# Half of a gated product moved to GpSimd, the mixing ahead of the next conv input, and gb's first half between ga's halves

## The chip, the cores and the metric

The kernel runs on the 8 cores of one Trainium2 chip. Each core computes one of the 8 batch elements with the same program; nothing is exchanged between cores. The metric is the device time in microseconds of the slowest core. Repeated runs of one kernel differ by a few tenths of a microsecond.

## The reference, cut to what matters

One mixer layer over 2048 latent tokens and 256 context tokens of width 1024. The normalised, modulated input goes through one projection into five parts: xa (input of a conv and a gated linear recurrence), ga (its gate), u and v (the spatial-gating part) and gb (the gate of that part).

```python
xa_x, ga_x, u_x, v_x, gb_x = split_proj(zx)
xc_x = short_conv(xa_x, conv_w[layer], conv_b[layer])
y_l, _, _ = rglru_bidir(xc_x, hf_c, hb_c, *lru_p)
y_s = chunk_sgu(gelu(u_x), gelu(v_x), ...)     # gelu(u) * (mix of normalised gelu(v) over 128 positions)
y = concatenate([y_l * silu(ga_x), y_s * silu(gb_x)])
x_new = x + g_x * (y @ w_out)
```

The recurrence of each direction needs two gates (sigmoids of 128x128 products of the conv output), `a = exp(..)`, `sqrt(1 - a*a)`, and a scan along the tokens. The product `gelu(u) * silu(gb)`, which the code calls gg, does not depend on the mixing, and it multiplies the mixing's result at the end.

## The kernel before, in words

Channels lie on the 128 partitions, tokens along the free dimension. A first stage (up to about 144 us) normalises and transposes the input, computes v for all tokens and xa for head 0. Then a loop over 8 heads of 128 channels follows (to about 443 us), then the output projection with the final norm (to the end). This case is about the loop over heads.

All five engines run programs written out by hand, in order, and wait for each other by counting semaphores. Per head h, each program issues in this order:

- **PE** (`pe_program`, L1046 to L1076): ga in two halves of 1024 tokens, gb's first half, then 12 gate products (`pe_gate`, L961) mixed with the two pieces of gb's second half and with u's two halves (`pe_half`, L931; a half of 1024 tokens is 16 matmuls). Then xa of head h+1, pieces 0 and 1 (`pe_xa`, L920, 16 matmuls of 388 columns each piece), the mixing of head h in two halves (`pe_mix`, L947), and xa piece 2 of head h+1.
- **ACT** (`act_program`, L568 to L600): Silu of ga's halves (L442) and of gb's first half (L436), gate activations (`act_gate`, L457) with gb's second half behind the fourth and u's halves (L428) behind the ninth and the twelfth; then exp (L467) and squared exp (L475) of both directions with the three conv taps of head h+1 (`act_tap`, L412) between and behind them, and two square roots (L482). Four table loads per head belong to this order.
- **DVE** (`dve_program`, L833 to L851): w of both directions (`dve_w`, L630), gg of both halves (`dve_gg`, L685), then `dve_mix` (L690, scale and bias on the mixed values, in PSUM) and `dve_fin` (L697, times gg, into V) of half 0 and the same of half 1. Then, for head h+1, the conv of three pieces (`dve_conv`, L617, three instructions each) and its cast to bf16 (`dve_cast`, L624); then u (`dve_u`, L636) and the scans (L643 to L650) of head h.
- **POOL** (`pool_program`, L356 to L377): issues the loads of the next weights as PE is through with the old ones, waits for gg of head h+1 (L374), and then computes, in halves, the sum of both directions (`pool_sum`, L391) and its product with silu(ga) (`pool_y`, L399) of head h.
- **SP** stores these products as spills (L274), and near the end loads weights and spills (L277 to L296).

PSUM is used as four pairs of banks of 1024 columns. Two lists, `HEAD_ALLOC` and `HEAD_FREE`, give the order in which PE takes pairs and in which readers release them; the n-th pair taken is the one released four places earlier, and PE waits for that release (`pe_free`, L885). In the kernel before, xa piece 2 takes the pair of the mixing's first half, so PE waits there for the first `dve_fin`. u's first half takes the pair of gate product 4, and gate product 3 that of gate product 0, each released by ACT.

The conv's second and third pieces on DVE wait for the taps, which ACT computes one head ahead. The first gate product of a head waits for `dve_cast`. `act_gb` waits until the product that read the buffer of silu(gb) last (`sp`) is done.

The last head has no next xa. After its last u matmul SP loads output weights over the projection's input (L277), on which PE's output stage waits; that stage later also waits for `v_y` (L1098), the last head's first product on DVE (L680), at the end of the chain u, scan, sum and product of `dve_u(14)` to `dve_scan7`.

Of the kernel before, what the change touches and what calls it, by code (L numbers as in the profile page):

```python
# [34 lines left out]
def build_nc():  # L35
# [33 lines left out]
    with contextlib.ExitStack() as es:  # L69
# [20 lines left out]
        with contextlib.ExitStack() as s1:  # L90
# [43 lines left out]
        d_yr = sem("d_yr")  # L134
        d_xr = [sem("d_xr%d" % i) for i in range(4)]
        d_out = [sem("d_out%d" % i) for i in range(4)]
        g_idz, g_ident, g_ones, g_negh, g_pad, g_rstd, g_vrs, g_ors, g_hs, g_y = [sem(n) for n in (
            "g_idz", "g_ident", "g_ones", "g_negh", "g_pad", "g_rstd", "g_vrs", "g_ors", "g_hs", "g_y")]
        a_cs, a_cast, a_e1, a_sp, a_ssq, a_xm, a_gv, a_tap, a_u, a_gb, a_ga, a_gate, a_a, a_a2, a_sq, a_pt, a_osq = [sem(n) for n in (
            "a_cs", "a_cast", "a_e1", "a_sp", "a_ssq", "a_xm", "a_gv", "a_tap", "a_u", "a_gb", "a_ga", "a_gate", "a_a", "a_a2", "a_sq", "a_pt", "a_osq")]  # L140
        v_cst, v_csb, v_cast, v_mod, v_gm, v_ms, v_xs, v_xm, v_gx, v_bt, v_bst, v_mv, v_ve, v_vh = [sem(n) for n in (
            "v_cst", "v_csb", "v_cast", "v_mod", "v_gm", "v_ms", "v_xs", "v_xm", "v_gx", "v_bt", "v_bst", "v_mv", "v_ve", "v_vh")]
        v_cv, v_xcb, v_w, v_u, v_h, v_hs, v_y, v_gg, v_mx, v_fin, v_og, v_pg, v_ox, v_oms, v_of = [sem(n) for n in (
            "v_cv", "v_xcb", "v_w", "v_u", "v_h", "v_hs", "v_y", "v_gg", "v_mx", "v_fin", "v_og", "v_pg", "v_ox", "v_oms", "v_of")]
        p_mk, p_mod, p_tr, p_v, p_gx, p_bt, p_xa, p_u, p_gb, p_ga, p_mix, p_gate, p_pt, p_o = [sem(n) for n in (
            "p_mk", "p_mod", "p_tr", "p_v", "p_gx", "p_bt", "p_xa", "p_u", "p_gb", "p_ga", "p_mix", "p_gate", "p_pt", "p_o")]

# [3 lines left out]
        def HEAD_ALLOC(h):  # L151
            g = [("g", h, j) for j in range(12)]
            ga, gb, u, mix = [[(n, h, i) for i in range(2)] for n in ("ga", "gb", "u", "mix")]
            a = [ga[0], ga[1], gb[0], g[0], g[1], gb[1], g[2], g[3], g[4], g[5],
                 g[6], g[7], u[0], g[8], g[9], g[10], u[1], g[11]]
            if h == 7:
                return a + mix
            return a + [("xa", h + 1, 0), ("xa", h + 1, 1)] + mix + [("xa", h + 1, 2)]

        def HEAD_FREE(h):  # L160
            g = [("g", h, j) for j in range(12)]
            ga, gb, u, mix = [[(n, h, i) for i in range(2)] for n in ("ga", "gb", "u", "mix")]
            a = [ga[0], ga[1], gb[0], g[0], g[1], g[2], g[3], gb[1], g[4], g[5],
                 g[6], g[7], g[8], u[0], g[9], g[10], g[11], u[1]] + mix
            if h == 7:
                return a
            return a + [("xa", h + 1, 0), ("xa", h + 1, 1), ("xa", h + 1, 2)]
# [143 lines left out]
        def pool_program(e):  # L311
            e.memset(ident, 0.0).then_inc(g_idz)
            e.wait_ge(g_idz, 1)
            e.affine_select(out=ident, in_=ident, pattern=[[-1, 128]], compare_op=ALU.not_equal,
                            fill=1.0, base=0, channel_multiplier=1).then_inc(g_ident)
            e.memset(ones_b, 1.0).then_inc(g_ones)
            e.memset(der[:, Q_NEGH:Q_NEGH + 1], -0.5).then_inc(g_negh)
            xm3 = k3(xmT[:], XP)
            e.memset(xm3[:, :, 0:1], 0.0).then_inc(g_pad)
            e.memset(xm3[:, :, 1 + C:X0], 0.0).then_inc(g_pad)  # L320
            e.memset(xm3[:, :, X0 + T:XP], 0.0).then_inc(g_pad)
            e.wait_ge(g_negh, 1)
# [24 lines left out]
            pool_vrs(e, 15)
            e.wait_ge(p_xa, 3)
            load_slice(e, 0, 128, d_rx)
            e.wait_ge(p_ga, 2)  # L350
            load_slice(e, 3, 1024 + 128, d_rga)
            e.wait_ge(p_gb, 2)
            load_slice(e, 2, 4096 + 128, d_rgb)
            e.wait_ge(p_u, 2)
            load_slice(e, 1, 2048 + 128, d_ru)
            for h in range(7):  # L356
                if h < 6:
                    e.wait_ge(p_gate, 12 * (h + 1))
                    load_wg(e, h + 2)
                    e.wait_ge(p_xa, 3 * (h + 2))  # L360
                    load_slice(e, 0, (h + 2) * 128, d_rx)
                    e.wait_ge(p_ga, 2 * (h + 2))
                    load_slice(e, 3, 1024 + (h + 2) * 128, d_rga)
                if h == 1:
                    e.dma_start(out=k3(W16[:, 4096:8192], 1024), in_=woutv[:, 8:12, :]).then_inc(d_wob[0], 16)
                if 2 <= h <= 4:
                    k0 = (12, 0, 4)[h - 2]
                    e.dma_start(out=k3(wo16_d[:, (h - 2) * 4096:(h - 1) * 4096], 1024), in_=woutv[:, k0:k0 + 4, :]).then_inc(d_wc[h - 2], 16)
                if h < 6:
                    e.wait_ge(p_gb, 2 * (h + 2))  # L370
                    load_slice(e, 2, 4096 + (h + 2) * 128, d_rgb)
                    e.wait_ge(p_u, 2 * (h + 2))
                    load_slice(e, 1, 2048 + (h + 2) * 128, d_ru)
                e.wait_ge(v_gg, 2 * h + 4)  # L374
                for i in range(2):
                    pool_sum(e, h, i)
                    pool_y(e, h, i)  # L377
            for tg in range(16):
                so = 64 + (tg % 4) * 4
                e.wait_ge(v_oms, tg + 1)  # L380
                e.tensor_tensor(out=st3[:, so + 2:so + 3], in0=st3[:, so + 1:so + 2], in1=der[:, Q_NEGH:Q_NEGH + 1], op=ALU.pow).then_inc(g_ors)
# [48 lines left out]
        def act_gb(e, h, i):  # L430
            e.wait_ge(p_gb, 2 * h + i + 1)
            if h == 0:
                e.wait_ge(p_v, 16)
            else:
                e.wait_ge(v_gg, 2 * h + i - 1)
            e.activation(out=sp[:, i * 1024:(i + 1) * 1024], in_=pslice(fpair("gb", h, i), 1024), func=AF.Silu).then_inc(a_gb)  # L436

        def act_ga(e, h, i):
# [85 lines left out]
        def act_program(e):  # L524
# [42 lines left out]
            e.wait_ge(p_tr, 18)  # L567
            for h in range(8):  # L568
                act_ga(e, h, 0)
                act_ga(e, h, 1)  # L570
                act_gb(e, h, 0)
                act_gate(e, h, 1, 0, 0)
                act_gate(e, h, 1, 0, 1)
                act_gate(e, h, 1, 0, 2)
# [104 lines left out]
            e.wait_ge(a_ga, 16)  # L679
            e.tensor_tensor(out=yh, in0=ti2[:, c0:c1], in1=yh, op=ALU.mult).then_inc(v_y)  # L680

        def dve_gg(e, h, i):
            e.wait_ge(a_gb, 2 * h + i + 1)
            e.wait_ge(a_u, 2 * h + i + 1)
            e.tensor_tensor(out=gub[:, i * 1024:(i + 1) * 1024], in0=gub[:, i * 1024:(i + 1) * 1024], in1=sp[:, i * 1024:(i + 1) * 1024], op=ALU.mult).then_inc(v_gg)  # L685

        def dve_mix(e, h, i):
            f = pslice(fpair("mix", h, i), 1024).rearrange("p (n c) -> p n c", c=128)
# [4 lines left out]
        def dve_fin(e, h, i):  # L693
            f = pslice(fpair("mix", h, i), 1024)
            e.wait_ge(v_mx, 2 * h + i + 1)
            e.wait_ge(v_gg, 2 * h + i + 1)
            e.tensor_tensor(out=V[:, h * T + i * 1024:h * T + (i + 1) * 1024], in0=f, in1=gub[:, i * 1024:(i + 1) * 1024], op=ALU.mult).then_inc(v_fin)  # L697

        def dve_bn(e, n):
# [57 lines left out]
        def dve_program(e):  # L757
# [75 lines left out]
            for h in range(8):  # L833
                s = 2 * h
                dve_w(e, s)
                dve_w(e, s + 1)
                dve_gg(e, h, 0)
                dve_gg(e, h, 1)
                dve_mix(e, h, 0)
                dve_fin(e, h, 0)  # L840
                dve_mix(e, h, 1)
                dve_fin(e, h, 1)
                if h < 7:
                    dve_conv(e, h + 1, 0)
# [156 lines left out]
        def pe_program(e):  # L1001
# [43 lines left out]
            i.then_inc(p_gx)  # L1045
            for h in range(8):  # L1046
                pe_ga(e, h, 0)
                pe_ga(e, h, 1)
                pe_gb(e, h, 0)
                pe_gate(e, h, 0)  # L1050
                pe_gate(e, h, 1)
                pe_half(e, "gb", h, 1, 0, 2, d_rgb)
# [12 lines left out]
                pe_half(e, "u", h, 1, 0, 1, d_ru)  # L1065
                pe_gate(e, h, 11)
                pe_half(e, "u", h, 1, 1, 1, d_ru).then_inc(p_u)
                if h < 7:
                    pe_xa(e, h + 1, 0)
                    pe_xa(e, h + 1, 1)  # L1070
                if h == 0:
                    e.wait_ge(v_vh, 16)
                pe_mix(e, h, 0)
                pe_mix(e, h, 1)
                if h < 7:
                    pe_xa(e, h + 1, 2)  # L1076
            sgu = [8, 9, 10, 11, 12, 13, 14]
            lru = [0, 1, 2, 3, 4, 5, 6, 7]
            e.wait_ge(d_wob[0], 16)
# [77 lines left out]
```

## Time and profile before

| what | value |
|---|---|
| median of 3 runs | 572.17 us (571.61 to 572.26) |
| the profiled execution's own time | 569.89 us |
| span of its slowest core (core 4) | 568.4 us |
| spans of the 8 cores | 566.0 to 568.4 us |
| busy of the span: PE, DVE, ACT, POOL | 84%, 80%, 68%, 24% |
| mean granted TensorE clock, core 4 | 0.964 |

Times in the rows are microseconds from the start of the span of core 4. The profiled execution took 1.5 us more than its span. In the slices of the page, DVE and ACT are both at 9 tenths or more over most of the loop over heads, and the end is PE's.

### The profile page before, as it was taken

How to read it: one execution, taken by the hardware profiler on the slowest of the kernel's cores; microseconds unless marked ns; L12 is line 12 of the kernel's file. 1: busy time of each engine (PE TensorE's matmuls, PEld its weight loads, DVE VectorE, ACT ScalarE, POOL GpSimd, SP SyncE). 2: the span in 40 equal slices, each digit the busy share in tenths (PEclk: the TensorE clock that was granted, in tenths of full speed). 3: DMA queues.
4: the chain of work that ended last, by engine and by line, in shares of the span. 5: the costliest groups of instructions: out<-in, count | busy, mean ns of one | idle time of the engine just before them, and what ended most of it. 6: DMA issues, size and time to landing. Idle time of an engine off the chain costs nothing.

```text
span 568.4 us, 7679 instructions; the slowest of 8 cores (566.0 to 568.4 us)
## 1 busy us (share of the span) xinstructions
PE 477.1 (84%) x2456; PEld 235.9 (41%) x2498; DVE 453.6 (80%) x455; ACT 386.0 (68%) x391; POOL 135.3 (24%) x135
## 2 busy tenths in 40 slices
PE   0136995998998998889989989979898899999992
PEld 0133554554444444344444443434443344444441
DVE  1234797687446999999999999999999978778784
ACT  2446775543389999989899899999898960212211
POOL 0001352221101117117145062071150320100101
PEclk9997898999998999998999999989999899999997
DMA  8999899520323432924844828716200692566642
GB/s 236 324 336 310 235 166 192 77 21 1 37 20 28 38 29 51 125 29 65 87 45 71 106 39 98 77 42 58 25 37 1 198 334 97 186 193 203 196 149 111
DMA packets 56199, 66.38 MB, mean 117 GB/s; under 512 B 40416, under 2 KB 40416, under 8 KB 54752
## 3 DMA queue, kind: packets, MB, share of 16 engines
q0 software_dynamic: 40800, 15.99, 27.5%
q1 hardware_dynamic: 15360, 49.89, 26.6%
q8 instruction: 21, 0.34, 0.3%
q14 instruction: 18, 0.15, 0.1%
HBM read 70.33 MB, written 14.68 MB: 150 GB/s over the span
## 4 chain that ended last, share of the span: by engine, by line
PE 65%; DVE 16%; issue 8%; DMA 6%; ACT 4%; DVEq 0%; SPq 0%; POOLq 0%; POOL 0%; ACTq 0%
PE ps L931 22%; PE ps L977 19%; PE ps L920 8%; PE ps L910 8%; DMA V<-ada_w 5%; PE ps L961 5%; DVE xc L617 5%; PE ps L990 2%; DVE ps L690 2%; DVE ti L630 2%; ACT ti L457 2%; DMA xmT<-wo 1%; DVE st L704 1%; DVE gub L685 1%; DVE V L697 1%
## 5 line engine op out<-in xcount | busy, mean ns | idle before, releaser
L931 PE MATMUL ps<-xmT,wr 128*128 128x512 bf16 x752 | 172.5, 378 | 5.2 <-ACT ti L457 4.2
L931 PEld LDWEIGHTS ps<-xmT,wr 128*128 128x128 bf16 x768 | 73.6, 97 | 94.8 <-issue 9.9
L920 PE MATMUL ps<-xmT,wr 128*128 128x388 bf16 x384 | 72.2, 348 | 19.2 <-DVE V L697 19.2
L617 DVE SCALAR_TENSOR_TENSOR xc<-ps,par,xc 128x770 f32<-128x770 f32 x72 | 72.1, 1017 | 5.0
L910 PE MATMUL ps<-W,xmT 128*128 128x512 bf16 x248 | 60.9, 403 | 11.2 <-ACT W L510 8.6
L306 POOL DMA_DIRECT2D wr<-w_in x32 | 31.6, 987 | 159.6 <-PE ps L931 148.0
L920 PEld LDWEIGHTS ps<-xmT,wr 128*128 128x128 bf16 x384 | 38.9, 102 | 50.1 <-issue 26.5
L630 DVE SCALAR_TENSOR_TENSOR ti<-ti,xc 128x2307 f32<-128x2307 f32 x16 | 40.2, 2548 | 11.1 <-ACT ti L457 11.1
L391 POOL TENSOR_TENSOR ti<-ti 128x1024 f32<-128x1024 f32 x14 | 33.1, 2365 | 57.2 <-DVE gub L685 57.2
L910 PEld LDWEIGHTS ps<-W,xmT 128*128 128x128 bf16 x256 | 26.2, 103 | 43.2 <-issue 18.4
L961 PE MATMUL ps<-xcb,wg 128*128 128x512 bf16 (+1 forms) x153 | 39.9, 357 | 5.0 <-ACT W L436 2.8
L636 DVE TENSOR_TENSOR ti<-ti,tr 128x2307 f32<-128x2307 f32 x16 | 40.4, 2562 | 3.8 <-ACT tr L482 3.8
L457 ACT ACTIVATE tr<-ps,der 128x1024 f32<-128x1024 f32 (+1 forms) x48 | 40.5, 909 | 0.0
L457 ACT ACTIVATE ti<-ps,der 128x1024 f32<-128x1024 f32 (+1 forms) x48 | 39.8, 911 | 0.0
L607 ACT ACTIVATE gub<-tr 128x1024 f32<-128x1024 f32 x8 | 8.5, 1057 | 45.9 <-DVE tr L874 45.9
L475 ACT ACTIVATE tr<-tr,der 128x2307 f32<-128x2307 f32 x16 | 37.0, 2312 | 1.5
L977 PE MATMUL ps<-xmT,V 128*128 128x512 bf16 x119 | 34.9, 392 | 3.1 <-DMA xmT<-wo 2.5
L467 ACT ACTIVATE a<-tr,der 128x2307 f32<-128x2307 f32 x16 | 36.9, 2306 | 0.1
L645 DVE TENSOR_TENSOR_SCAN ti<-a,ti 128x2048 f32<-128x2048 f32 x8 | 35.9, 4484 | 0.8
L420 ACT ACTIVATE gv<-ps 128x1024 f32<-128x1024 f32 x16 | 16.4, 1025 | 27.2 <-PE ps L910 27.0
L482 ACT ACTIVATE tr<-tr 128x2307 f32<-128x2307 f32 x16 | 33.3, 2120 | 0.1
L977 PE MATMUL ps<-xmT 128*128 128x512 bf16 x128 | 32.8, 379 | 0.0
(109 smaller groups left out, 745.4 us busy)
## 6 DMA issues: line engine op xcount, KB each, us to landing
V<-ada_w SPq DMA_DIRECT2D x8, 1024.0 KB, 14.2
xin<-x SPq DMA_DIRECT2D x16, 512.0 KB, 12.6
wr<-w_in POOLq DMA_DIRECT2D x32, 256.0 KB, 6.2
out<-tr SPq DMA_DIRECT2D x16, 512.0 KB, 3.6
V<-w_in SPq DMA_DIRECT2D x4, 1024.0 KB, 14.0
gub<-x SPq DMA_DIRECT2D x8, 512.0 KB, 4.6
a<-x SPq DMA_DIRECT2D x8, 512.0 KB, 4.8
yspill<-ystg SPq DMA_DIRECT2D x12, 256.0 KB, 2.0
```

The source lines that it names most:

```text
L457: e.activation(out=dst[:, c0:c1], in_=pslice(fpair("g", h, j), c1 - c0), func=AF.Tanh, scale=0.5, bias=der[:, hbo + col:hbo + col + 1]).th ...
L467: e.activation(out=a[:, 0:NV], in_=tr[:, 0:NV], func=AF.Exp, scale=der[:, Q_CH + col:Q_CH + col + 1], bias=der[:, Q_CH + col:Q_CH + col + ...
L475: e.activation(out=tr[:, 0:NV], in_=tr[:, 0:NV], func=AF.Exp, scale=der[:, Q_CL + col:Q_CL + col + 1], bias=der[:, Q_CL + col:Q_CL + col + ...
L617: e.scalar_tensor_tensor(out=xcp, in0=src[:, :, tp:tp + 385], scalar=par[:, P_CW + h * 4 + tp:P_CW + h * 4 + tp + 1], in1=xcp, op0=ALU.mul ...
L630: e.scalar_tensor_tensor(out=ti[:, 0:NV], in0=ti[:, 0:NV], scalar=1.0, in1=xc[:, 0:NV], op0=ALU.add, op1=ALU.mult).then_inc(v_w)
L636: e.tensor_tensor(out=ti[:, 0:NV], in0=ti[:, 0:NV], in1=trs[s % 2][:, 0:NV], op=ALU.mult).then_inc(v_u)
L645: e.tensor_tensor_scan(out=ti[:, XO:NV], data0=a[:, XO:NV], data1=ti[:, XO:NV], initial=ti[:, C - 1:C], op0=ALU.mult, op1=ALU.add).then_in ...
L910: i = e.matmul(pslice(c + hf * 512, 512), lhsT=xmT[:, k * XP + o:k * XP + o + 128], rhs=W16[:, k * 1024 + hf * 512:k * 1024 + (hf + 1) * 5 ...
L920: m = e.matmul(pslice(c + b * 512, 388), lhsT=wr[:, k * 128:(k + 1) * 128], rhs=xmT[:, k * XP + o:k * XP + o + 388], start=(k == 0), stop= ...
L931: m = e.matmul(pslice(c + b * 512, 512), lhsT=wr[:, slot * 1024 + k * 128:slot * 1024 + (k + 1) * 128], rhs=xmT[:, k * XP + o:k * XP + o + ...
L961: m = e.matmul(pslice(c + q0 - c0, q1 - q0), lhsT=wg2[:, wo:wo + 128], rhs=xcb[:, q0:q1], start=True, stop=True)
L977: m = e.matmul(pslice(c + hf * 512, 512), lhsT=lt, rhs=wo[:, hf * 512:(hf + 1) * 512], start=(first and kc == kcs[0]), stop=(last and kc = ...
```

## The change

GpSimd computes the first half of gg (`pool_gg`), DVE the second. POOL's wait for gg of head h+1 becomes a wait for w of head h+1, followed by `pool_gg(h + 1)` and then the sums of head h. DVE does both halves of the mix ahead of both halves of fin. PE does the mixing ahead of all three xa pieces, and gb's first half between ga's two halves; ACT follows in that. The PSUM lists follow: the mixing takes the pairs of gate products 9 and 10, xa piece 0 that of gate product 11, xa piece 1 that of u's second half, and xa piece 2 still that of the mixing's first half.

```diff
@@ HEAD_ALLOC, HEAD_FREE
-            a = [ga[0], ga[1], gb[0], g[0], g[1], gb[1], g[2], g[3], g[4], g[5],
+            a = [ga[0], gb[0], ga[1], g[0], g[1], gb[1], g[2], g[3], g[4], g[5],
...
-            return a + [("xa", h + 1, 0), ("xa", h + 1, 1)] + mix + [("xa", h + 1, 2)]
+            return a + mix + [("xa", h + 1, i) for i in range(3)]
...
-            a = [ga[0], ga[1], gb[0], g[0], g[1], g[2], g[3], gb[1], g[4], g[5],
+            a = [ga[0], gb[0], ga[1], g[0], g[1], g[2], g[3], gb[1], g[4], g[5],
@@ pool_program
             load_slice(e, 1, 2048 + 128, d_ru)
+            pool_gg(e, 0)
             for h in range(7):
...
                     load_slice(e, 1, 2048 + (h + 2) * 128, d_ru)
-                e.wait_ge(v_gg, 2 * h + 4)
+                e.wait_ge(v_w, 2 * h + 4)
+                pool_gg(e, h + 1)
                 for i in range(2):
                     pool_sum(e, h, i)
                     pool_y(e, h, i)
@@ act_gb
-                e.wait_ge(v_gg, 2 * h + i - 1)
+                e.wait_ge((g_gg, v_gg)[i], h)
@@ act_program
                 act_ga(e, h, 0)
+                act_gb(e, h, 0)
                 act_ga(e, h, 1)
-                act_gb(e, h, 0)
@@ the product gg
-        def dve_gg(e, h, i):
-            e.wait_ge(a_gb, 2 * h + i + 1)
-            e.wait_ge(a_u, 2 * h + i + 1)
-            e.tensor_tensor(out=gub[:, i * 1024:(i + 1) * 1024], in0=gub[:, i * 1024:(i + 1) * 1024], in1=sp[:, i * 1024:(i + 1) * 1024], op=ALU.mult).then_inc(v_gg)
+        def pool_gg(e, h):
+            e.wait_ge(a_gb, 2 * h + 1)
+            e.wait_ge(a_u, 2 * h + 1)
+            e.tensor_tensor(out=gub[:, 0:1024], in0=gub[:, 0:1024], in1=sp[:, 0:1024], op=ALU.mult).then_inc(g_gg)
+
+        def dve_gg(e, h):
+            e.wait_ge(a_gb, 2 * h + 2)
+            e.wait_ge(a_u, 2 * h + 2)
+            e.tensor_tensor(out=gub[:, 1024:2048], in0=gub[:, 1024:2048], in1=sp[:, 1024:2048], op=ALU.mult).then_inc(v_gg)
@@ dve_fin
-            e.wait_ge(v_gg, 2 * h + i + 1)
+            e.wait_ge((g_gg, v_gg)[i], h + 1)
@@ dve_program
-                dve_gg(e, h, 0)
-                dve_gg(e, h, 1)
+                dve_gg(e, h)
                 dve_mix(e, h, 0)
+                dve_mix(e, h, 1)
                 dve_fin(e, h, 0)
-                dve_mix(e, h, 1)
                 dve_fin(e, h, 1)
@@ pe_program
                 pe_ga(e, h, 0)
+                pe_gb(e, h, 0)
                 pe_ga(e, h, 1)
-                pe_gb(e, h, 0)
...
-                if h < 7:
-                    pe_xa(e, h + 1, 0)
-                    pe_xa(e, h + 1, 1)
                 if h == 0:
                     e.wait_ge(v_vh, 16)
                 pe_mix(e, h, 0)
                 pe_mix(e, h, 1)
                 if h < 7:
-                    pe_xa(e, h + 1, 2)
+                    for i in range(3):
+                        pe_xa(e, h + 1, i)
```

## Rows read from the trace of the kernel before

**Rows 1.** Spans and granted clock of the cores: the slowest core.

```profile
core 4: 568.4 us, clock 0.964
```

**Rows 2.** Windows, head 1: length, busy of PE, PEld, DVE, ACT, POOL, clock, DMA share, GB/s.

```profile
183.40:222.40 39.00, 35.29 (x185) 17.22 (x187) 37.30 (x24) 36.37 (x32) 11.52 (x8) 1.00 0.32 35
```

**Rows 3.** Timeline of DVE, heads 6 and 7: start, length, line, operation, idle before.

```profile
407.97 2.35 DVE L685 TENSOR_TENSOR gub<-gub,W 128x1024 f32<-128x1024 f32 x2
410.24 1.29 DVE L690 SCALAR_TENSOR_TENSOR ps<-ps,par,Bt 128x1024 f32<-128x1024 f32 x1
411.70 1.23 DVE L697 TENSOR_TENSOR V<-ps,gub 128x1024 bf16<-128x1024 f32 x1 [0.17 <-DVE ps L690]
...
415.44 3.26 DVE L617 SCALAR_TENSOR_TENSOR xc<-ps,par,xc 128x770 f32<-128x770 f32 x3
...
446.72 2.36 DVE L685 TENSOR_TENSOR gub<-gub,W 128x1024 f32<-128x1024 f32 x2
```

**Rows 4.** Timeline of ACT: first exp table load, head 2, last exp table load.

```profile
171.39 1.28 ACT L467 ACT_TABLE_LOAD   x1
...
210.61 1.28 ACT L467 ACT_TABLE_LOAD   x1
...
232.47 1.03 ACT L436 ACTIVATE W<-ps 128x1024 f32<-128x1024 f32 x1
...
243.29 1.28 ACT L428 ACT_TABLE_LOAD   x1 [1.29 <-PE ps L931]
...
248.94 1.28 ACT L467 ACT_TABLE_LOAD   x1
...
260.36 1.96 ACT L412 ACTIVATE xc<-ps,par 128x770 f32<-128x770 f32 x2
...
443.92 1.28 ACT L467 ACT_TABLE_LOAD   x1
```

**Rows 5.** Waits of ACT from 171.3 to 443.9: who for whom, us in total, times, longest.

```profile
ACT L428 <- PE ps L931: 9.0, 7, 1.3
ACT W L436 <- PE ps L931: 5.2, 11, 0.9
```

**Rows 6.** Timeline of PE, heads 1, 2 and 5.

```profile
218.20 2.80 PE L920 MATMUL ps<-xmT,wr 128*128 128x388 bf16 x16 [2.62 <-DVE V L697]
221.05 10.31 PE L931 MATMUL ps<-xmT,wr 128*128 128x512 bf16 x47
...
239.43 1.89 PE L931 MATMUL ps<-xmT,wr 128*128 128x512 bf16 x8 [0.52 <-ACT ti L457]
...
373.88 4.47 PE L920 MATMUL ps<-xmT,wr 128*128 128x388 bf16 x16 [3.04 <-DVE V L697]
```

**Rows 7.** Windows over that last xa piece; columns as in rows 2.

```profile
373.80:378.30 4.50, 4.42 (x16) 2.23 (x18) 4.19 (x4) 4.35 (x3) 4.31 (x2) 0.62 0.15 58
```

**Rows 8.** The line of POOL's sums: durations in ns, min/median/max.

```profile
L391 POOL TENSOR_TENSOR ti<-ti x14: 2349/2364/2383, 215.1 to 453.8; 128x1024 f32<-128x1024 f32 x14
```

**Rows 9.** Timelines of POOL and DVE where they meet; durations of one DVE line.

```profile
268.87 1.97 POOL L306 DMA_DIRECT2D wr<-w_in  x1 [3.83 <-PE ps L931]
...
269.00 1.37 DVE L624 CAST xcb<-xc 128x2307 bf16<-128x2307 f32 x1 [0.17 <-DVE xc L617]
...
456.37 2.00 POOL L399 TENSOR_TENSOR ystg<-ti,ystg 128x1024 bf16<-128x1024 f32 x1 [0.20 <-POOL ti L391]
...
458.07 2.71 DVE L636 TENSOR_TENSOR ti<-ti,tr 128x2307 f32<-128x2307 f32 x1 [3.80 <-ACT tr L482]
...
L636 DVE TENSOR_TENSOR ti<-ti,tr x16: 2536/2554/2715, 192.3 to 466.1; 128x2307 f32<-128x2307 f32 x16
```

**Rows 10.** Timelines of PE and DVE behind the last head.

```profile
449.56 1.01 PE L977 MATMUL ps<-xmT,V 128*128 128x512 bf16 x2 [2.50 <-DMA xmT<-wo]
...
473.46 1.22 DVE L680 TENSOR_TENSOR ystg<-ti,ystg 128x1024 bf16<-128x1024 f32 x1 [0.17 <-DVE ti L673]
...
474.16 1.04 PE L977 MATMUL ps<-xmT,V 128*128 128x512 bf16 x4
```

More of the change, by code:

```diff
@@ L136, in build_nc @@
         d_out = [sem("d_out%d" % i) for i in range(4)]
-        g_idz, g_ident, g_ones, g_negh, g_pad, g_rstd, g_vrs, g_ors, g_hs, g_y = [sem(n) for n in (
-            "g_idz", "g_ident", "g_ones", "g_negh", "g_pad", "g_rstd", "g_vrs", "g_ors", "g_hs", "g_y")]
+        g_idz, g_ident, g_ones, g_negh, g_pad, g_rstd, g_vrs, g_ors, g_hs, g_y, g_gg = [sem(n) for n in (
+            "g_idz", "g_ident", "g_ones", "g_negh", "g_pad", "g_rstd", "g_vrs", "g_ors", "g_hs", "g_y", "g_gg")]
         a_cs, a_cast, a_e1, a_sp, a_ssq, a_xm, a_gv, a_tap, a_u, a_gb, a_ga, a_gate, a_a, a_a2, a_sq, a_pt, a_osq = [sem(n) for n in (
@@ L142, in build_nc @@
             "v_cst", "v_csb", "v_cast", "v_mod", "v_gm", "v_ms", "v_xs", "v_xm", "v_gx", "v_bt", "v_bst", "v_mv", "v_ve", "v_vh")]
-        v_cv, v_xcb, v_w, v_u, v_h, v_hs, v_y, v_gg, v_mx, v_fin, v_og, v_pg, v_ox, v_oms, v_of = [sem(n) for n in (
-            "v_cv", "v_xcb", "v_w", "v_u", "v_h", "v_hs", "v_y", "v_gg", "v_mx", "v_fin", "v_og", "v_pg", "v_ox", "v_oms", "v_of")]
+        v_cv, v_xcb, v_w, v_u, v_h, v_hs, v_y, v_mx, v_fin, v_gg, v_og, v_pg, v_ox, v_oms, v_of = [sem(n) for n in (
+            "v_cv", "v_xcb", "v_w", "v_u", "v_h", "v_hs", "v_y", "v_mx", "v_fin", "v_gg", "v_og", "v_pg", "v_ox", "v_oms", "v_of")]
         p_mk, p_mod, p_tr, p_v, p_gx, p_bt, p_xa, p_u, p_gb, p_ga, p_mix, p_gate, p_pt, p_o = [sem(n) for n in (
```

## The prediction, made blind

> **What bounds the kernel now.** I read the spans first: the slowest core needs 568.4 us at a clock near full [rows 1], and all cores lie within half a per cent, so one core speaks for all. The profiled execution took 569.89 us in all, 2.28 below the median of 572.17; I work out differences on the former and set them against the latter. Then the windows by head: in a head of 39.0 us PE is busy 35.3, DVE 37.3, ACT 36.4 and POOL 11.5 [rows 2]. Three engines within 10% of the period: the reader should see that relieving one uncovers the next at once, and must ask for each of them how short its own loop can get.
>
> DVE's timeline: from one gg to the next are 446.72 - 407.97 = 38.75 us, and between them stand only the 0.17 pauses behind an instruction on which the next depends [rows 3]. DVE paces such a head.
>
> ACT's timeline: seven periods from the first to the last exp table load take 443.92 - 171.39 = 272.53 us, 38.93 on average; the period that ends at 248.94 took 38.33 [rows 4]. ACT's waits tell the two apart. The third Silu from PSUM (gb's first half, after ga's two) starts in that short head without a wait, at 232.47 [rows 4]; in four of the seven it waits for PE (11 waits of that line in rows 5, of which gb's second half has one in each head). The wait at the first u half is 1.29 us in each head, 9.0 in seven [rows 4, 5], and it is a circle: u's first half takes the PSUM pair of gate product 4, so PE starts it only once ACT has released that (PE's 0.52 us wait for a gate activation at 239.43 [rows 6]), and ACT then waits for those 16 matmuls. **So 38.33 us is the floor of ACT and PE together**, with ACT never late for anything else.
>
> PE's timeline: ahead of xa piece 2 it idles for the first fin, 2.6 to 3.0 us a head; behind that idle time the 16 matmuls take 2.80 us, or 4.47 [rows 6] with the granted clock at 0.62 of full over their window, that is, at 1.2 GHz for most of it and 2.4 behind [rows 7]. Four of the seven are of the slow kind, and those delay the third Silu.
>
> **The change, part by part.** *DVE.* One gg goes: two start to start take 410.24 - 407.97 = 2.27, so 1.13. With both mixes first, no instruction depends on the one just ahead: two gg last 2.35 but hand over after 2.27, an overlap of 0.08, so a mix costs 1.29 - 0.08 = 1.21 and a fin 1.23 - 0.08 = 1.15; four take 4.72 in place of 415.44 - 410.24 = 5.20 [rows 3]. Saved: 0.48. DVE's own period becomes 38.75 - 1.13 - 0.48 = 37.14 us, under ACT's floor. So DVE will start waiting, for the tap of conv piece 1, some 1.2 us per head.
>
> *The loop across the engines.* What decides whether the third Silu still waits runs over two heads: second tap done on ACT, conv piece 1 to the end of w on DVE, fin of half 0, xa piece 2, three halves on PE, third Silu, ACT up to the next second tap. Its terms: DVE from conv piece 1 (415.44 + 3.26 = 418.70) to the end of w (446.72) 28.02; one gg, two mixes, one fin 1.13 + 2.42 + 1.23 = 4.78 [rows 3]; xa piece 2 from 218.20 to 221.05, 2.85; three halves 10.31 [rows 6]; ACT from 232.47 to the end of the second tap, 260.36 + 1.96 / 2 = 261.34, 28.87 [rows 4]; three handovers between engines, an estimate of 0.5 from the 0.17 and 0.20 pauses of rows 3 and 9. Sum 75.33, or 37.67 per head, below 38.33: the third Silu no longer waits. With xa piece 2 at the low clock (4.47 in place of 2.80, 1.67 more) it is 77.00, or 38.50: 0.17 above the floor. PE, busy 35.3 of then 38.3, will still idle by some 2 us ahead of xa piece 2, so the clock can still fall there; with the idle time somewhat shorter than now, I take two of seven heads, 0.3 us, with 0 and 1.2 as ends.
>
> So the heads give 7 x (38.93 - 38.33) = 4.2 us, less 0.3.
>
> *The mixing ahead of xa on PE* takes pairs that ACT released ahead of u's last activation and costs PE nothing; xa pieces 0 and 1 come by 16 small matmuls (0.9 us) later, and their taps, which stand behind exp and squared exp on ACT, do not notice. Without this move, mixing would reach DVE about when two gg end, and the saved gg would become a wait.
>
> *gb's first half between ga's.* The sum of the three halves is the same on PE and ACT. The load of the next ga weights, on POOL's queue, is released by 10.31 / 3 = 3.4 us later, and behind it wait the gb load, whose own release comes later still, and four loads of output weights, needed only behind the heads; the weights that land are used a head later. SP's queue is not passed by anything. The wait in `act_gb` for POOL's product is for that of the head before, long done.
>
> *gg's first half on POOL.* The nearest row is its sum of two arrays of the same shape: 2.36 us [rows 8]. It starts behind the wait for w: earliest a handover (0.2) after it, latest when DVE's own gg has ended (1.22). I take the late end, because POOL and DVE hold each other up in the trace: a DMA issue of POOL took 1.97 around a cast on DVE, and `dve_u`, 2.55 as median, took 2.71 where POOL's last product ran into it [rows 9]. Then POOL is done 1.22 + 2.36 + 0.2 = 3.78 after w, and DVE wants it at 1.13 + 2.42 = 3.55: fin 0.2 later, 0.1 per head in the loop, which has that slack. The two mixes are the cover; without them 2.4 would be open. The Trainium skill, "SBUF — State Buffer", section "Who interferes with whom", has it that a DVE instruction with two SBUF inputs and a GpSimd one that reads SBUF exclude each other for a whole instruction, whoever issues first; by that the late start is the case, and the sum stays.
>
> *POOL's sums* behind it, 2 x (2.36 + 0.20 + 2.00) = 9.1 us [rows 8, 9], start 3.78 after w in place of 2.35 + 0.2, 1.2 later. Up to head 5 only SP's spills wait for them, with time to spare. Those of head 6 end at 458.37 now, in the last `dve_u(14)` chain [rows 9]. In the loop above the second tap ends 261.34 - 248.94 = 12.40 behind the exp table load, so the next exp table load comes 38.33 - 12.40 = 25.93 behind a tap, and w ends a handover and 28.02, 28.19, behind it: 2.26 after the table load, where it is 446.72 - 443.92 = 2.80 now [rows 3, 4]. So the sums end later by 1.2 less 0.5, 0.7 deeper into that chain. That chain ends in the product done at 473.46 + 1.22 = 474.68, and PE's first matmul that needs it, the last of four at 474.16, stood 3 x 10.31 / 48 later (three halves are 48 matmuls), at 474.80 [rows 6, 10]: 0.12 of slack. So between 0 and 0.6 us is lost here; I take 0.3.
>
> *The end.* PE's output stage starts on a load that u's last matmul releases, waiting 2.50 us [rows 10]; all that shifts with the heads. Sum: 4.2 - 0.3 - 0.3 = 3.6 us: **568.6**.
>
> **The rivals.** *DVE is all that counts*: then the heads gain 7 x (38.93 - 37.14) = 12.5 us: 559.6. For it: rows 3. Against it: the 1.29 us circle is in each head, and the 38.33 period had no other wait of note. 0.06.
>
> *Nothing is gained*: POOL's product reaches fin 1 us late in place of 0.2 and each xa piece 2 runs at the low clock: (77.00 + 0.8) / 2 = 38.9, the present mean, so 572.2, 571 to 573.2. For it: slow starts behind idle time are the more frequent kind now. Against it: both must come together. 0.16.
>
> *Slower: POOL comes first.* If gg on POOL starts ahead of gg on DVE, the latter begins 0.2 + 2.36 = 2.56 after w, and DVE's period is 28.02 + 2.56 + 1.13 + 4.72 + 3.26 = 39.69: 7 x 0.76 = 5.3 us lost, 577.5. It decides from the point at which DVE's gg is not ready within 0.2 us after w. Against it: gg stands right behind w in DVE's program, and its last input, u's second half, is done by 443.92 where w ends at 446.72 [rows 3, 4]; DVE gains 0.5 on ACT, and 2.3 are left. For it: how the two engines start is shown in rows 9 for other pairs alone. The Trainium skill, "Perfetto Trace Analysis", section "Optimizing Scalar/DVE Operations", warns that offloading between these two might not help, as they share a read port. 0.14.
>
> **How the numbers follow.** A measurement of this kernel tells about 0.2% (1.1 us) from no change. The forecast has 0.64; its own range is 567.4 to 570.2: from 4.2 gained, with run scatter of some half a microsecond, to 4.2 - 1.2 - 0.6 = 2.4. The range of 8 in 10 takes in the case of no gain and leaves out the other two (0.20): 567.0 to 573.2. Faster 0.64 + 0.06 = 0.70, same 0.16, slower 0.14.
>
> **What would show it.** Exp table loads 38.3 to 38.5 apart; no wait at the third Silu, and 1.29 still at u; DVE idle 1 to 1.3 us a head for the tap of conv piece 1; gg on POOL of about 2.36 starting about 1.2 after w; PE idle some 2 us ahead of xa piece 2; `dve_u(14)` at about 3 us. Wrong would be: periods of 37.2 (DVE alone counted), DVE's gg of 3.5 or a wait of that length ahead of it, a wait of fin for POOL above 0.5, or another wait in ACT's gates that closes the gap.

## The result, and the profile after

Six runs of each kernel: 568.90 us in place of 572.21 as median, a ratio of 0.995 (95% interval 0.9936 to 0.9963), so 2.9 us or 0.5% faster by the ratio. 568.6 was forecast. One run of the kernel before (650.39 us) counts as slow and is left out of the ratio, and in the experiments below one half of a chip often ran at a lower granted clock than the other, whatever the kernel, so that they are given by the mean span of the cores on undisturbed halves, over all timed runs, against the kernel before on the same chip.

The slowest core of the profiled execution, and ACT's timeline on it (start, length, line, operation, idle before; ACT's Silu of ga is L444 here, that of gb L438, u L430, the exp table load L469):

```profile
core 5: 567.7 us, clock 0.967
...
171.36 1.28 ACT L469 ACT_TABLE_LOAD   x1
...
210.48 1.28 ACT L469 ACT_TABLE_LOAD   x1
...
232.33 1.03 ACT L444 ACTIVATE ystg<-ps 128x1024 bf16<-128x1024 f32 x1
...
243.15 1.28 ACT L430 ACT_TABLE_LOAD   x1 [1.29 <-PE ps L937]
...
248.81 1.28 ACT L469 ACT_TABLE_LOAD   x1
...
271.08 1.02 ACT L444 ACTIVATE ystg<-ps 128x1024 bf16<-128x1024 f32 x1 [0.31 <-PE ps L937]
...
275.94 1.03 ACT L438 ACTIVATE W<-ps 128x1024 f32<-128x1024 f32 x1 [0.45 <-PE ps L937]
...
287.74 1.28 ACT L469 ACT_TABLE_LOAD   x1
...
441.67 1.28 ACT L469 ACT_TABLE_LOAD   x1
```

Seven periods take 441.67 - 171.36 = 270.31 us where they took 272.53 [rows 4]. The one that ends at 248.81 is 38.33 long, the floor of the prediction to the hundredth, with no wait at the third Silu (232.33) and the 1.29 at u as before. The next one, to 287.74, is 38.93: its third Silu waits 0.31, and gb's second half 0.45 where it waits 0.26 in the short heads. The seven are 39.12, 38.33, 38.93, 38.33, 38.33, 38.33 and 38.94.

Why some are longer stands in PE's timeline: xa piece 2 in the heads that end at 287.74 and 326.07.

```profile
256.10 4.13 PE L926 MATMUL ps<-xmT,wr 128*128 128x388 bf16 x16 [2.33 <-DVE V L704]
...
294.45 2.80 PE L926 MATMUL ps<-xmT,wr 128*128 128x388 bf16 x16 [1.74 <-DVE V L704]
```

Behind 2.33 us of idle time the 16 matmuls took 4.13 (granted clock 0.66 of full over the 3.9 us from 256.1, so mostly 1.2 GHz), behind 1.74 us 2.80. [Rows 6] had 2.6 to 3.0 of idle time. Over the eight cores of this execution, the 19 periods longer than 38.4 are exactly those in which xa piece 2 took more than 4 us; idle times of 2.33 that were followed by 2.8 us of matmuls left the period at 38.33.

DVE and POOL around w, in the same head, and DVE's waits for ACT over the heads:

```profile
246.15 5.01 DVE L632 SCALAR_TENSOR_TENSOR ti<-ti,xc 128x2307 f32<-128x2307 f32 x2
251.07 1.22 DVE L692 TENSOR_TENSOR gub<-gub,W 128x1024 f32<-128x1024 f32 x1
252.21 2.48 DVE L697 SCALAR_TENSOR_TENSOR ps<-ps,par,Bt 128x1024 f32<-128x1024 f32 x2
254.62 2.35 DVE L704 TENSOR_TENSOR V<-ps,gub 128x1024 bf16<-128x1024 f32 x2
256.89 3.25 DVE L619 SCALAR_TENSOR_TENSOR xc<-ps,par,xc 128x770 f32<-128x770 f32 x3
261.29 1.02 DVE L619 SCALAR_TENSOR_TENSOR xc<-ps,par,xc 128x770 f32<-128x770 f32 x1 [1.14 <-ACT xc L414]
...
251.43 3.09 POOL L687 TENSOR_TENSOR gub<-gub,W 128x1024 f32<-128x1024 f32 x1 [2.11 <-DVE ti L632]
...
DVE xc L619 <- ACT xc L414: 9.1, 7, 1.9
```

From gg to the first conv DVE needs 256.89 - 251.07 = 5.82 us; it was 415.44 - 407.97 = 7.47 [rows 3], 1.65 more; 1.13 + 0.48 had been worked out. The freed time appears where it was expected, as a wait for the second tap, 1.14 in a short head. POOL's product begins 0.27 after w's end (251.16), shows 3.09 us and ends at 254.52, and fin begins at 254.62 with no wait.

The end of the heads differs by core. Core 0, whose last head was short (DVE's last chain, PE's first matmul that needs it, POOL's last product of head 6):

```profile
454.94 3.04 DVE L638 TENSOR_TENSOR ti<-ti,tr 128x2307 f32<-128x2307 f32 x1 [5.98 <-ACT tr L484]
...
470.64 1.23 DVE L682 TENSOR_TENSOR ystg<-ti,ystg 128x1024 bf16<-128x1024 f32 x1 [0.17 <-DVE ti L675]
...
472.01 0.38 PE L983 MATMUL ps<-xmT,V 128*128 128x512 bf16 x1 [0.85 <-DVE ystg L682]
...
453.56 2.00 POOL L401 TENSOR_TENSOR ystg<-ti,ystg 128x1024 bf16<-128x1024 f32 x1 [0.20 <-POOL ti L393]
```

`dve_u(14)` meets POOL's product deeper than before and takes 3.04 (2.71 in [rows 9]); PE waits 0.85 for the end of its chain.

**Where the time went.** Over the eight cores of the two profiled executions, the seven periods average 272.75 before and 269.90 after: 2.85 gained. From the last head's first exp to the end it is 123.34 and 123.92: 0.58 lost. All that lies ahead of the first exp table load, where the change only moves gb in head 0, took 0.9 more in the second execution, so the two spans differ by less than the medians.

In head 0 POOL's product went first, as the durations have it. Ahead of it DVE waits for u, and both products are released together (DVE's row of that head, then POOL's):

```profile
171.44 3.62 DVE L692 TENSOR_TENSOR gub<-gub,W 128x1024 f32<-128x1024 f32 x1 [6.75 <-ACT gub L430]
...
171.60 2.37 POOL L687 TENSOR_TENSOR gub<-gub,W 128x1024 f32<-128x1024 f32 x1
```

POOL's product takes 2.37, as it does alone, and DVE's 3.62 in place of 1.22, although its row starts 0.16 earlier: the price of 2.4 that the slower rival worked with, paid once.

### The profile page after: what moved, and what is told of

Its sections match the earlier page's. It is cut to its first block, busy times and chain, and to the rows that moved or that the text cites. A ratio compares the mean times of both kernels' runs of the same rounds, so it can differ in the third digit from the quotient of the medians.

```text
span 567.7 us, 7721 instructions; the slowest of 8 cores (563.3 to 567.7 us)
## 1 busy us (share of the span) xinstructions
PE 478.3 (84%) x2498; PEld 234.3 (41%) x2498; DVE 445.3 (78%) x447; ACT 385.7 (68%) x391; POOL 155.6 (27%) x143
## 4 chain that ended last, share of the span: by engine, by line
PE 39%; DVE 19%; issue 18%; DMA 9%; ACT 8%; POOL 3%; SPq 2%; DVEq 0%; POOLq 0%; ACTq 0%
PE ps L983 19%; PE ps L937 8%; DMA V<-ada_w 5%; DVE xc L619 5%; DVE ti L632 4%; PE ps L916 4%; PE ps L926 4%; POOL gub L687 3%; DMA xin<-x 3%; DVE ti L638 2%; PE ps L967 2%; ACT a L469 2%; DVE st L711 2%; DMA xmT<-wo 1%; ACT xc L414 1%
## 5 line engine op out<-in xcount | busy, mean ns | idle before, releaser
L937 PE MATMUL ps<-xmT,wr 128*128 128x512 bf16 x768 | 174.9, 378 | 5.7 <-ACT ti L459 4.2
L926 PE MATMUL ps<-xmT,wr 128*128 128x388 bf16 x384 | 70.7, 343 | 15.2 <-DVE V L704 15.2
L306 POOL DMA_DIRECT2D wr<-w_in x32 | 28.3, 883 | 155.2 <-PE ps L937 146.1
L632 DVE SCALAR_TENSOR_TENSOR ti<-ti,xc 128x2307 f32<-128x2307 f32 x16 | 40.2, 2548 | 11.1 <-ACT ti L459 11.1
L983 PE MATMUL ps<-xmT,V 128*128 128x512 bf16 x128 | 36.8, 395 | 3.5 <-DMA xmT<-wo 3.5
L459 ACT ACTIVATE ti<-ps,der 128x1024 f32<-128x1024 f32 (+1 forms) x48 | 39.8, 912 | 0.0
L469 ACT ACTIVATE a<-tr,der 128x2307 f32<-128x2307 f32 x16 | 36.9, 2305 | 0.1
L383 POOL TENSOR_TENSOR st<-st,der 128x1 f32<-128x1 f32 x16 | 8.8, 548 | 98.7 <-DVE st L886 98.7
L687 POOL TENSOR_TENSOR gub<-gub,W 128x1024 f32<-128x1024 f32 x8 | 24.0, 3002 | 38.7 <-DVE ti L632 38.6
```

Source lines behind the costliest of these rows:

```text
L459: e.activation(out=dst[:, c0:c1], in_=pslice(fpair("g", h, j), c1 - c0), func=AF.Tanh, scale=0.5, bias=der[:, hbo + col:hbo + col + 1]).th ...
L469: e.activation(out=a[:, 0:NV], in_=tr[:, 0:NV], func=AF.Exp, scale=der[:, Q_CH + col:Q_CH + col + 1], bias=der[:, Q_CH + col:Q_CH + col + ...
L632: e.scalar_tensor_tensor(out=ti[:, 0:NV], in0=ti[:, 0:NV], scalar=1.0, in1=xc[:, 0:NV], op0=ALU.add, op1=ALU.mult).then_inc(v_w)
L687: e.tensor_tensor(out=gub[:, 0:1024], in0=gub[:, 0:1024], in1=sp[:, 0:1024], op=ALU.mult).then_inc(g_gg)
L926: m = e.matmul(pslice(c + b * 512, 388), lhsT=wr[:, k * 128:(k + 1) * 128], rhs=xmT[:, k * XP + o:k * XP + o + 388], start=(k == 0), stop= ...
L937: m = e.matmul(pslice(c + b * 512, 512), lhsT=wr[:, slot * 1024 + k * 128:slot * 1024 + (k + 1) * 128], rhs=xmT[:, k * XP + o:k * XP + o + ...
```

## The experiments

Mean span over the undisturbed halves in us, with 95% intervals; periods are the distances of the exp table loads in the profiles.

| kernel | mean span | less than before, same chip | periods |
|---|---|---|---|
| before, first chip | 567.97 +- 0.18 | | |
| a, product and DVE's order only | 579.15 +- 1.19 | -11.18 | 38.5 to 42.0 |
| b, mixing ahead only | 566.46 +- 0.25 | 1.51 | 38.3 to 39.8 |
| c, gb behind ga again | 565.80 +- 0.24 | 2.17 | 38.33, three of 38.9 to 39.1 |
| d, 12 matmuls added | 564.09 +- 0.55 | 3.88 | 38.32 to 38.36, all |
| before, second chip | 567.54 +- 0.18 | | |
| e, early table load | 563.93 +- 0.31 | 3.61 | 38.16, two of 38.9 |
| f, before with early table load | 566.95 +- 0.38 | 0.59 | 38.2 to 40.6 |
| g, DVE's product behind the mixes | 565.28 +- 0.35 | 2.26 | 38.33, one to three of 38.9 to 39.1 |
| i, one fin twice | 565.21 +- 0.22 | 2.33 | 38.33, two or three of 38.9 to 39.2 |
| before, third chip | 567.70 +- 0.20 | | |
| j, the changed kernel | 565.27 +- 0.22 | 2.43 | 38.33, two or three of 38.9 to 39.1 |
| h, added matmuls and early load | 562.52 +- 0.54 | 5.18 | 38.15 to 38.18, all |
| k, mix and fin in turn | 565.88 +- 0.27 | 1.82 | 38.33, two to four of 38.4 to 39.5 |

**a: only the product on GpSimd and DVE's order.**

```diff
-            return a + mix + [("xa", h + 1, i) for i in range(3)]
+            return a + [("xa", h + 1, 0), ("xa", h + 1, 1)] + mix + [("xa", h + 1, 2)]
...
                 pe_ga(e, h, 0)
-                pe_gb(e, h, 0)
                 pe_ga(e, h, 1)
+                pe_gb(e, h, 0)
...
+                if h < 7:
+                    pe_xa(e, h + 1, 0)
+                    pe_xa(e, h + 1, 1)
...
                 pe_mix(e, h, 0)
                 pe_mix(e, h, 1)
                 if h < 7:
-                    for i in range(3):
-                        pe_xa(e, h + 1, i)
+                    pe_xa(e, h + 1, 2)
```

(ACT's order and the lists follow PE's as in the kernel before.)

> Only the product on GpSimd and the new order of mix and fin on DVE; PE does xa pieces 0 and 1 ahead of the mixing and gb's first half behind ga's, as in the kernel before. Theory (the loop across engines, with ACT and PE's circle as floor): mixing is ready 5.3 us later, DVE waits for it some 1.4 us a head, fin comes later by as much, and the loop is (75.33 + 1.4) / 2 = 38.4 us with xa piece 2 at full clock and 39.2 with it at the low one: between 568.5 and 572, and DVE's wait for the mixing (4.1 us in the heads before) rises to some 10 us. Rival (the gain is DVE's freed time alone, the place of the mixing does not matter): the time of the changed kernel, 568.9 within 0.4, and no such wait.

Neither came: over all timed runs it is 11.2 us slower than the kernel before, its cores between 572.6 and 583.8. In the profiled execution two causes show. PE on core 6 (572.6), then DVE and its waits on core 4 (580.2):

```profile
297.50 4.47 PE L926 MATMUL ps<-xmT,wr 128*128 128x388 bf16 x16 [3.53 <-DVE V L704]
...
258.11 2.48 DVE L697 SCALAR_TENSOR_TENSOR ps<-ps,par,Bt 128x1024 f32<-128x1024 f32 x2 [3.33 <-PE ps L953]
...
DVE ps L697 <- PE ps L953: 11.2, 5, 3.3
```

The expected wait for the mixing is there (11.2 us), but the loop that decides is a shorter one that the expectation left out: xa piece 2, three halves, gates, u, xa pieces 0 and 1, mixing, two mixes and a fin on DVE, and xa piece 2 again. A second mix ahead of the first fin adds 1.2 us to it, PE idles 3.5 us, and the 16 matmuls run at the low clock in five of seven heads of core 6, whose periods are then 40.0 to 40.2. Core 6, 4.6 us over the mean of the kernel before, has this cause alone.

The other three cores (577.5 to 580.2) also show the slower rival of the prediction. PE, DVE and POOL on core 4, heads 0 and 1, and PE's next xa piece 2:

```profile
178.92 5.33 PE L926 MATMUL ps<-xmT,wr 128*128 128x388 bf16 x16 [3.53 <-DVE V L704]
...
211.77 5.94 DVE L692 TENSOR_TENSOR gub<-gub,W 128x1024 f32<-128x1024 f32 x1 [0.67 <-ACT gub L430]
...
211.93 2.38 POOL L687 TENSOR_TENSOR gub<-gub,W 128x1024 f32<-128x1024 f32 x1
214.24 2.38 POOL L393 TENSOR_TENSOR ti<-ti 128x1024 f32<-128x1024 f32 x1
...
221.49 4.81 PE L926 MATMUL ps<-xmT,wr 128*128 128x388 bf16 x16 [4.83 <-DVE V L704]
```

Behind an xa piece 2 of 5.33 us, DVE waits 0.67 for u, and its product takes 5.94 in place of 1.22: it is held through POOL's product and the sum behind it. The next xa piece 2 then waits 4.83. This happens twice on core 4 and once each on cores 5 and 7, with waits of 0.5 to 0.7, each time in the head behind an xa piece 2 of 5.33, which occurs nowhere else on the four cores; the period that follows is 41.5 to 42.0. How the 11.2 us divide between the two causes in the other executions is not shown. So this part alone loses; it pays only beside the other.

**b: only the mixing ahead of xa on PE**, that is, the first and the last part of the edit above the other way round, in the kernel before.

> Only the mixing ahead of xa on PE and its PSUM pairs; both halves of the product on DVE as before. Theory: DVE's own period of 38.75 stays, only its waits for the mixing go (0.38 in some heads): 571 to 571.7, a gain of 0.5 to 1.2 us. Rival (PE's order is what gained): 568.9 within 0.5.

1.51 us: a little over the theory's 1.2 and under the rival's 3. As expected, DVE's wait for the mixing (4.1 us over the heads of core 4 in the kernel before) is gone on core 4. PE's order alone brings 1.51 of the 2.17 us that all parts but gb's move gain on the same chip (c, next); the product on POOL and DVE's order add 0.66 +- 0.35.

**c: gb's first half behind ga's two again.** The edit is that of `act_program`, `pe_program` and the two lists alone.

> The changed kernel with gb's first half behind ga's two halves again on PE and ACT. Theory: this part costs and gains nothing: 568.9 within 0.4, exp table loads 38.3 to 39 apart as in the changed kernel. Rival (the new place of gb matters): over 569.7 or under 568.1.

2.17 us under the kernel before, where the changed kernel is 2.43 under it on another chip, with the same periods: this part does nothing that these intervals show.

c's profile also shows the slower rival at work in the heads, on core 2 alone (granted clock 0.881), beside core 0 of the same half (0.894). DVE's product on core 2, POOL's rows there, and DVE's product on core 0:

```profile
301.57 5.92 DVE L692 TENSOR_TENSOR gub<-gub,W 128x1024 f32<-128x1024 f32 x1 [2.45 <-ACT gub L430]
...
301.72 2.37 POOL L687 TENSOR_TENSOR gub<-gub,W 128x1024 f32<-128x1024 f32 x1
304.04 2.36 POOL L393 TENSOR_TENSOR ti<-ti 128x1024 f32<-128x1024 f32 x1
...
291.45 1.22 DVE L692 TENSOR_TENSOR gub<-gub,W 128x1024 f32<-128x1024 f32 x1
```

Where DVE reaches its product before u is done, both engines are released together, POOL goes first and DVE is held through POOL's product and the sum behind it: 4.7 us more, in six heads of core 2 in a row (5.92 to 6.21). Its span is 609.9, core 0's 585.7. On core 0 DVE's product waits for u once, by 0.15, and takes 1.22 in every head but the first. Core 2 has four xa pieces 2 of 5.17 to 5.33 us in these heads, as ahead of the held products of a, and its neighbours none over 3.4; what put it there was not tried.

**d: PE's idle time filled.** In xa piece 1 of heads 1 to 7:

```diff
                 o = 385 * (2 * i + b)
+                if h >= 1 and i == 1 and b == 1:
+                    for r in range(12):
+                        e.matmul(pslice(c + b * 512, 388), lhsT=wr[:, 0:128], rhs=xmT[:, o:o + 388], start=True, stop=True)
                 for k in range(8):
```

> The changed kernel with 12 matmuls of 388 columns added in xa piece 1, whose results the following matmuls overwrite, so that PE's idle time ahead of xa piece 2 falls from 2.3 to about 0.3 us. Theory (what the heads lack to 38.33 us is the low clock of xa piece 2, 0.6 to 0.8 us in each head that has it): all 16 matmuls of xa piece 2 take 2.8 us in every head, all exp table loads but the first are 38.33 apart, and the time falls by 1 to 2 us, to 567 to 568. Rival (the long heads have another cause, such as POOL's product or the tap): the matmuls may be fast, but heads of 38.9 remain and the time stays within 0.4 of 568.9.

The row of xa piece 2 on core 4, and ACT's waits over the heads:

```profile
293.28 2.79 PE L929 MATMUL ps<-xmT,wr 128*128 128x388 bf16 x16 [0.36 <-DVE V L704]
...
ACT L430 <- PE ps L940: 9.0, 7, 1.3
ACT W L438 <- PE ps L940: 1.8, 7, 0.3
```

As the theory has it, and further: the first period, which was to be excepted, is 38.32. No wait at the third Silu is left, and the longer heads of the changed kernel are shown to come from the low clock of xa piece 2.

**e: the Gelu table ahead of the wait at u.**

```diff
         def act_u(e, h, i):
+            if i == 0:
+                e.activation(out=st3[:, 80 + h:81 + h], in_=par[:, P_CW:P_CW + 1], func=AF.Gelu_apprx_tanh)
             e.wait_ge(p_u, 2 * h + i + 1)
```

> The changed kernel with a one-column Gelu on ACT ahead of the wait for u's first half, so that the table load stands beside that wait and not behind it. Theory (ACT and PE's circle at u is the floor of 38.33): u's first activation starts about 1.1 us earlier behind gate product 8, the floor falls to about 37.3, and DVE's 37.14 and the loop across engines (37.7, or 38.5 with the low clock) come next: periods of 37.5 to 38.5, 564 to 567. Rival (the floor is DVE's or the two-head loop's): periods stay at 38.3 and more, 568.9 within 0.5.

The floor fell, but by 0.17 us, not by 1.1. ACT and PE on core 4:

```profile
353.83 1.28 ACT L426 ACT_TABLE_LOAD   x1
355.12 0.20 ACT L426 ACTIVATE st<-par 128x1 f32<-128x1 f32 x1
355.23 1.00 ACT L432 ACTIVATE gub<-ps 128x1024 f32<-128x1024 f32 x1
356.14 2.48 ACT L461 ACTIVATE tr<-ps,der 128x1024 f32<-128x1024 f32 x3
359.54 1.02 ACT L432 ACTIVATE gub<-ps 128x1024 f32<-128x1024 f32 x1 [0.93 <-PE ps L939]
...
351.24 1.89 PE L939 MATMUL ps<-xmT,wr 128*128 128x512 bf16 x8 [0.52 <-ACT ti L461]
...
357.50 1.89 PE L939 MATMUL ps<-xmT,wr 128*128 128x512 bf16 x8
```

u's first half is activated early, and ACT then waits 0.93 us at u's second half: from the release of gate product 4's pair PE works without a pause until 359.39, the end of u (351.24 to 357.50 + 1.89, 8.15 us). The circle is that work, and the wait at u's first half was only where ACT met it.

**f: the same edit in the kernel before.**

> The kernel before with the same early Gelu. Theory: there DVE's own 38.75 is what most heads are held by, so ACT's shorter circle gains little: 570.5 to 572.2. Rival (ACT is the bound already in the kernel before): a gain as in the changed kernel, 2 to 5 us, 567 to 570.

0.59 us, within the theory's range: ACT is not what mainly holds the kernel before.

**g: DVE's product behind the two mixes.**

```diff
-                dve_gg(e, h)
                 dve_mix(e, h, 0)
                 dve_mix(e, h, 1)
+                dve_gg(e, h)
```

> The changed kernel with DVE's product behind the two mixes. POOL's product (3.09 us in the changed kernel, where it runs into DVE's product) then starts beside the mixes, with one input in SBUF each besides PSUM. Theory (the two exclude each other where both read two arrays from SBUF): POOL's product takes 2.36 to 2.45, DVE's product, which begins at its end, 1.22 to 1.5; the time stays within 0.4 of 568.9, as POOL was in time before fin anyway. Rival (a product on POOL is slower than a sum, or slower while DVE works at all): it stays at 3.1.

POOL and DVE on core 6:

```profile
329.32 2.37 POOL L687 TENSOR_TENSOR gub<-gub,W 128x1024 f32<-128x1024 f32 x1 [1.62 <-DVE ti L632]
331.65 3.34 POOL L393 TENSOR_TENSOR ti<-ti 128x1024 f32<-128x1024 f32 x1
...
331.35 1.42 DVE L692 TENSOR_TENSOR gub<-gub,W 128x1024 f32<-128x1024 f32 x1
```

POOL's product is 2.37 us beside the mixes; DVE's, which begins 0.34 before that one's end, takes 1.42 in place of 1.22; and POOL's sum, which runs into DVE's product, 3.34 in place of 2.36. Whichever comes second is stretched. The time does not change by anything that these intervals show (2.26 under the kernel before, against 2.43 for j on another chip), as expected.

**i: the second fin of heads 0 to 6 done twice**, 1.40 us more for DVE per head, worked out from a fin of 1.23 and a pause of 0.17 (`v_f2` is a new semaphore).

```diff
+            if i == 1 and h < 7:
+                e.tensor_tensor(out=V[...], in0=f, in1=gub[...], op=ALU.mult).then_inc(v_f2)
+                e.wait_ge(v_f2, h + 1)
             e.tensor_tensor(out=V[...], in0=f, in1=gub[...], op=ALU.mult).then_inc(v_fin)
```

> The changed kernel with the second fin done twice in heads 0 to 6, which adds 1.23 + 0.17 = 1.40 us to DVE per head. Theory (DVE has 1.2 us a head to spare, and waits that long for the tap of conv piece 1): the wait for the tap goes from 9 us in seven heads to about 0, DVE's period is 37.14 + 1.40 = 38.54, and the time rises by at most 2 us, to 569 to 571. Rival (DVE still sets the pace): 7 x 1.4 = 9.8 us more, 578.5.

It costs nothing that shows: 2.33 us under the kernel before, where the changed kernel is 2.43 under it on another chip (j). On core 6 the wait for the tap has shrunk from 9.1 us to this:

```profile
DVE xc L620 <- ACT xc L415: 0.3, 1, 0.3
```

DVE does not set the pace of the changed kernel.

**k: mix and fin in turn again**, with the product still on POOL.

```diff
                 dve_mix(e, h, 0)
+                dve_fin(e, h, 0)
                 dve_mix(e, h, 1)
-                dve_fin(e, h, 0)
                 dve_fin(e, h, 1)
```

> The changed kernel with DVE's old order of mix and fin (mix, fin, mix, fin). POOL's product ends 3.4 us after w, DVE wants it at 1.13 + 1.46 = 2.6. Theory (both mixes first are the cover of POOL's product, and DVE has 1.2 us to spare): fin waits for POOL about 0.8 us a head, DVE's own period becomes 37.14 + 0.48 + 0.8 = 38.4, the tap's wait goes to about 0, and the time stays within 0.8 of the changed kernel's. Rival (a wait of DVE for POOL goes straight into the time): 7 x 0.8 = 5.6 us more.

DVE's wait for POOL on core 4:

```profile
DVE V L704 <- POOL gub L687: 6.7, 6, 1.1
```

1.1 us in six heads, more than the 0.8 expected, and the kernel loses 0.6 us against j, its neighbour on the chip, not 5.6: the wait eats DVE's spare time, and the wait for the tap is down to 0.4 on that core.

**j and h: the changed kernel again, and both additions together** (edits of d and e).

> The changed kernel as it is, beside the next two on one chip, as the point of comparison: exp table loads 38.33 apart, with 0.6 to 0.8 us more in each head whose xa piece 2 runs at the low clock; 2.2 to 3.3 us under the kernel before.

> The changed kernel with the 12 added matmuls and with the early Gelu. Theory (the low clock and the circle of ACT and PE are two separate costs): every exp table load 38.16 apart, 267.1 us for the seven periods in place of 269.5 to 270.4, and about 3 us under the changed kernel, 5 to 6 under the one before. Rival (the added matmuls hold up PE once ACT's floor falls): periods of 38.33 and more remain, and it is no faster than with one of the two.

j repeats the result: a ratio of 0.9953 (0.9928 to 0.9978) to the kernel before. h is at 0.9901 (0.9876 to 0.9927), 5.2 us under the kernel before and 2.8 under j, with every period 38.15 to 38.18 on all eight cores. It beats both kernels; its output is the same, since the added matmuls are overwritten.

## Why the prediction was right, and where it missed

The mechanism held in the main: DVE's freed time is not the gain, since ACT and PE's circle takes over at 38.33 us. The nearness of 568.6 to 568.9 is partly luck: 3.6 us were forecast, the medians differ by 3.3, but the heads and the end, which the forecast is added up from, gave 2.85 - 0.58 = 2.27 between the two profiled executions.

- **DVE.** 1.65 us less between gg and conv, against 1.61 worked out; 1.14 of waiting for the tap, against 1.2. Experiment i spends that time without cost. The first rival (559.6) falls by this.
- **The floor of 38.33.** Right as a number, and d shows it in each head. What makes it was placed too narrowly: the text has ACT waiting for u's first 16 matmuls, and e moves that wait without shortening the circle by more than 0.17 us. By e it is PE's whole stretch up to the end of u.
- **The low clock: the step that was mis-sized.** It was priced at 0.17 us per head, by sharing what its 1.67 us add to the loop over two heads; with two heads, 0.3 us in all. Measured: three of seven heads on the slowest core (two or three on every core), 0.60 each in the two later ones and 0.79 in the first, 270.31 - 7 x 38.33 = 2.0 us. The delay of a single slow xa piece 2 is not shared between two heads: the third Silu starts 0.42 late at once (271.08 - 232.33 is 38.75), gb's second half then waits 0.19 more, which the loop of the prediction leaves out, and only the head after it has the slack.
- **POOL's product.** Forecast to start when DVE's product ends, 1.22 after w, and to take 2.36; it starts 0.27 after w and shows 3.09, which includes being held. It ends at 3.36, and fin, forecast 0.2 late, does not wait. The Trainium skill, "SBUF — State Buffer", section "Who interferes with whom", was cited for whoever issues first holding the other; g agrees in both directions (1.42 for DVE, 3.34 for POOL), though the trace shows the held one as a longer instruction rather than a later one, so that who came first is read from the durations.
- **The end.** 0.3 was taken, between 0 and 0.6; the stretch behind the last head's first exp grew by 0.58 on average. `dve_u(14)` at 3.0 and PE's wait of 0.82 to 0.85 are the forecast cause on the four cores whose last head is short; PE then gets past that wait 31.2 us after the last exp table load, where in the kernel before, with waits of 0.4 to 0.5 on six cores, it was 30.8 to 30.9. That is 0.3 to 0.5 on these cores; what else the 0.58 holds is not shown. On core 5 PE waited 3.5 us for its weights instead; that wait runs from 0.6 to 3.5 us over the cores of both kernels, and why was not tried.
- **The mixing ahead of xa.** It was given no gain of its own; b gains 1.51 by it alone, most of what the whole change gains. That the saved gg would otherwise become a wait was right in kind and far too mild: a loses 11.2 us, through PE's own loop, which the prediction did not work out, and through DVE held behind POOL.
- **The rival of no gain** needed fin 1 us late for POOL and a low clock in every xa piece 2; fin does not wait, and the low clock comes in two or three of seven.
- **The slower rival** (POOL first) arose in head 0 alone of the changed kernel's profile, and there with its price: DVE's product 2.40 longer. In the seven other heads DVE's began first and POOL's was the one stretched. In head 0 the price did not set the pace: in d, with the same order there, the first period of core 4 is 38.32. The point from which it was to decide, DVE's product not ready within 0.2 us after w, is borne out by a on cores 4, 5 and 7 (waits of 0.5 to 0.7) and by core 2 of c, and there its price was set too low: POOL's sum is let past as well, 4.7 us in place of 2.4.

## What to carry to other kernels

Where three engines are within a tenth of the period, work out for each the shortest loop that it closes, across engines, before costing a move: the gain is the distance to the next loop, here at most 0.6 us of the 1.65 that DVE gave up, and 0.4 on average, as some heads stay longer. Where matmuls behind a wait run at the lower clock, matmuls whose results are overwritten can be the cheapest repair (d, 1.7 us under c on the same chip, and c differs from the changed kernel in nothing that shows), as long as that engine has the idle time. A part of a change can lose alone (a) and still add something beside another (c against b): test the parts both ways. And a product given to a second engine should not become ready for both at one moment: here an order that holds by 2.35 us of slack (in the changed kernel u is done by 248.81 and w at 251.16) was lost on three cores of a, where DVE's product then took 5.9 to 6.2 us in place of 1.22.

## What was not expected of the hardware

On core 5 of the changed kernel, idle times of 2.33 us ahead of the same 16 matmuls were followed by 4.13 and 4.45 us in some heads and by 2.79 in others; after the idle times of 1.5 to 1.8 us in this execution they took 2.8 on every core. A table load placed beside a wait hid its 1.28 us completely, and the period fell by 0.17. DVE's product, with its row begun some 0.15 us ahead of POOL's, was held through two whole POOL instructions (5.94 on core 4 of a, 5.92 on core 2 of c, in place of 1.22).
